# Two rings of PSUM banks by lifetime, and the last norm-sum matmul held back by one block

## The edit

The ring of eight banks (five while norm sums are built, which own banks 5 to 7) becomes two rings of four: banks 0 to 3 "short", for what is copied out at once, and 4 to 7 "long", for the operand that a deferred product reads. While norm sums are built they own the first two or three short banks; the remaining short banks and the four long ones, from the oldest on, form the working ring (five banks in pass 0, six in pass 1). The norm-sum matmuls are emitted with one held back, so that each comes after the matmuls of one more block; at the end of a phase all are emitted.

```diff
--- before.py
+++ after.py
@@ -376,17 +376,30 @@
         ALLST = [b for r in STAB for b in r] + [b for r in STFB for b in r] + [STPB]
         SSB = [P.buf(f"SS{n}") for n in range(9)]
 
-        state = {"bank": 0, "slot": 0, "rs": 0, "tt": 0, "ring": list(range(8)), "issued": 0}
-
-        def bank():
-            ring = state["ring"]
-            b = ring[state["bank"] % len(ring)]
-            state["bank"] += 1
+        state = {"slot": 0, "rs": 0, "tt": 0, "issued": 0, "sp": 0, "lp": 0, "dp": 0, "down": None}
+
+        SHORT = [0, 1, 2, 3]
+        LONG = [4, 5, 6, 7]
+
+        def bank(kind="short"):
+            if state["down"] is not None:
+                ring = state["down"]
+                b = ring[state["dp"] % len(ring)]
+                state["dp"] += 1
+            elif kind == "long":
+                b = LONG[state["lp"] % 4]
+                state["lp"] += 1
+            else:
+                b = SHORT[state["sp"] % 4]
+                state["sp"] += 1
             return PS[:, b, :], BANKB[b]
 
         def stats_begin(pi):
-            state["ring"] = [0, 1, 2, 3, 4]
-            return {"pend": [], "banks": {tbi: (PS[:, 5 + tbi, :], BANKB[5 + tbi]) for (tbi, _, _) in tblocks(pi)}}
+            tbs = tblocks(pi)
+            nst = len(tbs)
+            state["down"] = SHORT[nst:] + [LONG[(state["lp"] + i) % 4] for i in range(4)]
+            state["dp"] = 0
+            return {"pend": [], "banks": {tbi: (PS[:, SHORT[j], :], BANKB[SHORT[j]]) for j, (tbi, _, _) in enumerate(tbs)}}
 
         def stats_add(acc, c, tbi, t0, n, first, last):
             P.op("act", lambda e: e.activation(out=H[:, c, t0:t0 + n], in_=X[:, c, t0:t0 + n], func=AF.Square),
@@ -396,13 +409,15 @@
                                                                     start=first, stop=last),
                                             reads=[HB[c][tbi], C_ONES], writes=[bkb]))
 
-        def stats_flush(acc):
-            for f in acc["pend"]:
+        def stats_flush(acc, keep=1):
+            pend = acc["pend"]
+            n = max(0, len(pend) - keep)
+            for f in pend[:n]:
                 f()
-            acc["pend"] = []
+            acc["pend"] = pend[n:]
 
         def stats_end():
-            state["ring"] = list(range(8))
+            state["down"] = None
 
         def rsbuf():
             r = state["rs"] % 2
@@ -553,7 +568,7 @@
                             out=X[:, mo, t0:t0 + n], in0=bk[:, 0:n], in1=X[:, mo, t0:t0 + n], op=ALU.add),
                             reads=[bkb, XB[mo][tbi]], writes=[XB[mo][tbi]])
                         stats_add(acc, mo, tbi, t0, n, mo == 0, mo == KC - 1)
-            stats_flush(acc)
+            stats_flush(acc, keep=0)
             return acc
 
         def conv_tail(pi, tbi, t0, n, gi, w0, w1, ta, tab, tbb_ap, tbbb, extra_reads):
@@ -602,7 +617,7 @@
                     bcol = pvc(PV_FB + i * 22 + m)
                     for (tbi, t0, n) in tblocks(pi):
                         bg, bgb = bank()
-                        ba, bab = bank()
+                        ba, bab = bank("long")
                         for k in range(KC):
                             P.op("pe", lambda e, k=k, mm=mm, t0=t0, n=n, bg=bg, wv=wv: e.matmul(
                                 bg[:, 0:n], lhsT=wv[:, k, mm * 128:(mm + 1) * 128], rhs=H[:, k, t0:t0 + n],
@@ -668,7 +683,7 @@
                 halo_in(pi, gi, st_ap, stb)
                 w0, w1, w2 = (pvc(PV_AC + j * 24 + k * 8 + jc) for k in range(3))
                 for (tbi, t0, n) in tblocks(pi):
-                    banks = [bank() for _ in range(3)]
+                    banks = [bank(), bank(), bank("long")]
                     for k in range(KC):
                         for bi, (bk, bkb) in enumerate(banks):
                             P.op("pe", lambda e, k=k, bi=bi, t0=t0, n=n, bk=bk, wv=wv: e.matmul(
@@ -717,7 +732,7 @@
                 tbi = t0 // 512
                 halves = []
                 for h in range(2):
-                    bk, bkb = bank()
+                    bk, bkb = bank("short" if h == 0 else "long")
                     wv, wsb = wvs[h]
                     for k in range(KC):
                         P.op("pe", lambda e, k=k, t0=t0, bk=bk, wv=wv: e.matmul(
@@ -776,7 +791,7 @@
                             in0=bs[:, 0:n].rearrange("p (a t) -> p a t", a=nsub),
                             in1=bbv.unsqueeze(1).to_broadcast([128, nsub, 128]), op=ALU.add),
                             reads=[bsb, C_PBC], writes=[tab])
-                        bu, bub = bank()
+                        bu, bub = bank("long")
                         for k in range(KC):
                             P.op("pe", lambda e, k=k, d4=d4, t0=t0, n=n, bu=bu, wv=wv: e.matmul(
                                 bu[:, 0:n], lhsT=wv[:, k, d4 * 128:(d4 + 1) * 128], rhs=H[:, k, t0:t0 + n],
```

## What the kernel has to compute

```python
D_MODEL, DEPTH, D_FF = 1024, 4, 2816      # BATCH 8 x SEQ 2048; DEC_BATCH 128 x DEC_SEQ 8

def rmsnorm(x, g):
    y = x * lax.rsqrt(jnp.mean(x * x, axis=-1, keepdims=True) + EPS)
    return y * g

def short_conv_mixer(h, prev, w_in, w_conv, w_out):          # layers 0 and 3
    bg, cg, v = jnp.split(h @ w_in, 3, axis=-1)
    y, new_prev = causal_dwconv3(cg * v, prev, w_conv)
    return (bg * y) @ w_out, new_prev

def chunk_mlp_mixer(h, w_in, g_v, w_s, bias, w_out):         # layer 1
    u, v = jnp.split(h @ w_in, 2, axis=-1)
    v = rmsnorm(v, g_v)
    ...
    return (u * s) @ w_out, v

def pool_mixer(h, prev, start_pos, w_group, scale):          # layer 2: windows 2, 4, 8, 16
    ...
    d = (pooled - h).reshape(Bn, L, POOL_GROUPS, POOL_GROUP_DIM)
    y = jnp.einsum('blgc,gce->blge', d, w_group).reshape(Bn, L, D)
    return y * scale, xp[:, -POOL_STATE:]

def conv_ffn(h, prev, w_up, w_conv, b_conv, w_down):         # every layer
    g, a = jnp.split(h @ w_up, 2, axis=-1)
    gc, new_prev = causal_dwconv3(g, prev, w_conv)
    return (jax.nn.silu(gc + b_conv) * a) @ w_down, new_prev

# trunk: for each layer x = x + mixer(rmsnorm(x)); x = x + conv_ffn(rmsnorm(x)); then rmsnorm
```

## Where the time went without the edit

| | before |
|---|---|
| time, median of 3 (lowest) | 3166.46 us (3164.73) |
| the profiled execution: time, span | 3166.94 us, 3165.3 us |
| spans of the eight cores | 3156.1 to 3165.3 us |
| granted TensorE clock, mean of a core | 0.950 to 0.956 |
| TensorE matmul busy | 2789.7 us (88%) |
| VectorE, ScalarE, GpSimd busy | 1596.4 (50%), 1186.9 (37%), 205.9 us (7%) |
| share of the chain that ended last | PE 64%, DVE 16%, ACT 11%, issue 6% |

### Its profile

The page is one execution under the profiler, slowest core; times in us unless marked ns, Lnnn a source line. Parts: engine busy times, 40 slices in busy tenths (PEclk is TensorE's granted clock), DMA queues, the critical chain, the costliest instruction groups (busy, mean ns, idle before and its releaser), DMA issues.

```text
span 3165.3 us, 43781 instructions; the slowest of 8 cores (3156.1 to 3165.3 us)
## 1 busy us (share of the span) xinstructions
PE 2789.7 (88%) x14608; PEld 1304.2 (41%) x14608; DVE 1596.4 (50%) x2515; ACT 1186.9 (37%) x2679; POOL 205.9 (7%) x270
## 2 busy tenths in 40 slices
PE   4889998899946999888998799999999299999997
PEld 1434444444422445444444334444444134443443
DVE  2446625566258661545642546615662766255652
ACT  2236623266213661224641325512452055223541
POOL 0000000000033000000000000000000500000000
PEclk9999999999977999999999899999999699999999
DMA  6323333233321333332324543343343233443443
GB/s 156 65 43 67 59 59 71 54 61 58 54 43 27 67 55 60 57 54 52 66 51 81 139 77 67 68 83 57 67 76 66 46 63 68 74 70 71 81 83 90
DMA packets 43483, 214.05 MB, mean 68 GB/s; under 512 B 5376, under 2 KB 7552, under 8 KB 29056
## 3 DMA queue, kind: packets, MB, share of 16 engines
q0 software_dynamic: 29664, 185.61, 33.3%
q1 hardware_dynamic: 13600, 25.64, 2.4%
HBM read 384.54 MB, written 12.29 MB: 125 GB/s over the span
## 4 chain that ended last, share of the span: by engine, by line
PE 64%; DVE 16%; ACT 11%; issue 6%; SPq 2%; DMA 1%; DVEq 0%; ACTq 0%; POOL 0%; POOLq 0%
PE PS L648 20%; PE PS L607 11%; PE PS L610 11%; PE PS L674 11%; PE PS L548 5%; DVE RB L570 4%; DVE RB L572 4%; ACT RB L622 4%; PE PS L723 2%; PE PS L781 2%; PE PS L395 2%; DVE H L532 2%; ACT RB L630 1%; ACT H L392 1%; DVE RB L811 1%
## 5 line engine op out<-in xcount | busy, mean ns | idle before, releaser
L610 PE MATMUL PS<-H,WS 128*128 128x512 bf16 (+1 forms) x3520 | 1155.6, 349 | 22.6 <-DVE RA L632 22.6
L607 PE MATMUL PS<-H,WS 128*128 128x512 bf16 (+1 forms) x3520 | 1156.6, 349 | 18.9 <-DVE H L532 14.9
L648 PE MATMUL PS<-RA,WS 128*128 128x512 bf16 (+1 forms) x3520 | 673.4, 349 | 11.8 <-DVE RA L632 11.8
L570 DVE SCALAR_TENSOR_TENSOR RB<-RB,PV 128x512 f32<-128x512 f32 x520 | 349.0, 671 | 452.0 <-ACT RB L622 443.4
L392 ACT ACTIVATE H<-X 128x512 bf16<-128x512 f32 x320 | 178.6, 566 | 928.9 <-DVE X L652 585.3
L610 PEld LDWEIGHTS PS<-H,WS 128*128 128x128 bf16 x3520 | 344.7, 98 | 390.5 <-issue 79.3
L607 PEld LDWEIGHTS PS<-H,WS 128*128 128x128 bf16 x3520 | 344.6, 98 | 367.1 <-issue 64.1
L648 PEld LDWEIGHTS PS<-RA,WS 128*128 128x128 bf16 x3520 | 315.2, 98 | 349.0 <-issue 20.1
L620 ACT COPY RB<-PS 128x512 f32<-128x512 f32 (+1 forms) x440 | 230.3, 523 | 571.4 <-DVE RB L572 297.4
L674 PE MATMUL PS<-H,WS 128*128 128x512 bf16 (+1 forms) x1920 | 369.3, 355 | 61.6 <-DVE RA L700 30.9
L652 DVE TENSOR_TENSOR X<-PS,X 128x512 f32<-128x512 f32 x160 | 97.9, 612 | 568.7 <-PE PS L648 461.6
(11 more groups left out here) (75 smaller groups left out, 1128.2 us busy)
## 6 DMA issues: line engine op xcount, KB each, us to landing
WS<-wstream POOLq DMA_DIRECT2D x108, 1024.0 KB, 8.1
WS<-wstream POOLq DMA_DIRECT2D x64, 704.0 KB, 6.4
WS<-wstream POOLq DMA_DIRECT2D x32, 768.0 KB, 6.7
X<-xT SPq DMA_DIRECT2D x32, 256.0 KB, 7.0
yT<-X SPq DMA_DIRECT2D x32, 256.0 KB, 3.0
STF<-st_f SPq DMA_DIRECT2D x1, 1496.0 KB, 10.3
o_f<-STF SPq DMA_DIRECT2D x1, 1496.0 KB, 11.1
PBC<-pbc SPq DMA_DIRECT2D x1, 1024.0 KB, 16.6
```

Of the source, the lines that this page charges most:

```text
L570: P.op("dve", lambda e: e.scalar_tensor_tensor(out=b_, in0=g1, scalar=w1, in1=a_, op0=ALU.mult, op1=ALU.add), reads=[GB[gi], tab] + extra_ ...
L607: P.op("pe", lambda e, k=k, mm=mm, t0=t0, n=n, bg=bg, wv=wv: e.matmul(bg[:, 0:n], lhsT=wv[:, k, mm * 128:(mm + 1) * 128], rhs=H[:, k, t0:t ...
L610: P.op("pe", lambda e, k=k, mm=mm, t0=t0, n=n, ba=ba, wv=wv: e.matmul(ba[:, 0:n], lhsT=wv[:, k, 256 + mm * 128:256 + (mm + 1) * 128], rhs= ...
L648: P.op("pe", lambda e, m=m, t0=t0, n=n, bk=bk, wv=wv: e.matmul(bk[:, 0:n], lhsT=wv[:, m, :], rhs=INNER[:, m, t0:t0 + n], start=(m == 0), s ...
```

## Measured

Change in run time: -2.6%.

The changed kernel takes 0.9744 of the time before (95% interval 0.9731 to 0.9757), which on 3166 us is 3085 us: 81 us faster. The ratio compares undisturbed executions of both kernels; the median over all executions of the changed kernel, 3177.4 us, holds several in which one die ran at a lower clock.

What follows compares the result with a forecast made beforehand. The prediction took TensorE to bound the kernel and summed 31 us (deferral), 28 us (rings in the short convolution) and 8 us (down-projection start) to 67 us, less a few for reappearing waits: forecast 3104 us, range 3088 to 3130.

Steps and rivals of the forecast that it cites:

- 14 bank waits of the short convolution: Short convolution: 30.9 us of waits for banks held by the deferred product, ended by a long ring of four.
- The waits at the end of each phase: Norm-sum waits at the end of each phase: claimed to stay, since everything is flushed there; no size given.
- the up projection's: FFN up projection: 22.6 us of waits claimed to stay, each bank coming round after four blocks before and after.
- Waits are added to the end one for one: Wherever the change acts: TensorE, busy 88% of the span, has its waits added to the end one for one.
- 31 us for the deferral: Norm-sum matmuls held back by one: output projections 20 us, down projections 5 us, pooling perhaps 6 us, together 31 us.
- 28 us net for the short convolution: Short convolution's rings: 30.9 us of bank waits ended, 3 us perhaps given back by the short ring, net 28 us.
- 20 us for 21 places in the output projections: Three output projections, seven places each: norm-sum wait of 0.96 us behind a 128-column block goes, 20 us.
- 5 us for 28 places in the down projections: FFN down projections: norm-sum waits estimated at 0.2 us at 28 places go, 5 us.
- The short ring may give back 3 us: Short convolution: short ring comes round two blocks later, behind the 128-column block, perhaps losing 0.2 us each time, 3 us.
- strongest way to a slower kernel: Short convolution: ScalarE's copy and VectorE's product lag, costing 2 us at 80 blocks, time near 3250 us; slower given 0.04.
- The start of the down projection no longer lands on a bank of the last FFN block, 8 us: Start of the FFN down projection: no wait for a bank of the last FFN block, perhaps 8 of 11.8 us gained.
- Pooling: Pooling: holds back one of two norm-sum matmuls, gaining perhaps 6 us.

Runs made afterwards that it cites:

- the rings alone: The changed kernel with every norm-sum matmul emitted at once, nothing held back, so against the kernel before only the rings are new; ratio 0.9878, 39 us gained.
- the deferral alone: The kernel before with only the norm-sum matmul held back by one, banks as before; ratio 0.9868, 42 us gained.

## Looking back

### Why the prediction was right in kind and too small

The main cause of the 81 us: in the pass with 128-column blocks, TensorE lost two kinds of stop. It no longer waits for a PSUM bank that the short convolution's deferred product holds (39 us, measured with the rings alone), and it waits for norm sums 30 times instead of 85, over both passes (42 us, measured with the deferral alone). The two parts add up to 80 us; they do not depend on each other.

- **Where the gain lies: right.** The forecast named the norm-sum waits behind 128-column blocks and the 14 bank waits of the short convolution. Both went: 53.0 to 20.1 us of idle time, and 30.9 us to none. The waits at the end of each phase (1.51 us each in pass 1 before, 1.29 after) and the up projection's (22.6 and 19.5 us) all but stayed, as said.
- **"Waits are added to the end one for one": wrong, and this is the step that failed.** The forecast priced each wait by the profile's idle column, 31 us for the deferral and 28 us net for the short convolution; they measured 42 and 39. The two are 22 us short. The whole is only 14 short of the 67 us that the forecast added up, because 8 us in that sum for the down projections never came; that is luck, and the few us taken off for new waits, down to 62, made it worse. Two things are missing from the idle column.
- **First, 0.16 us hidden in every wait.** A 512-column matmul is drawn 0.38 us long, while in a run of them the next starts 0.22 us after it. A 128-column one is drawn 0.22 us long and the next starts 0.06 us after it, so eight of them, drawn as 0.61 us, which the forecast took for the cover, hold TensorE for 0.45 us. The idle time is counted from the drawn end, so a stop costs TensorE its idle time and 0.16 us more, which the page books as busy. One output tile of the short convolution (three blocks) took 14.0 us before and takes 11.7 us now; the 2.30 us are 2.14 us of idle and 0.16. Core 1 before, TensorE at the start of two such tiles (line 674 is the short convolution's projection):

```profile
110.38 11.86 PE L674 MATMUL PS<-H,WS 128*128 128x512 bf16 x72 [2.14 <-DVE RA L700]
...
124.38 1.89 PE L674 MATMUL PS<-H,WS 128*128 128x512 bf16 x8 [2.14 <-DVE RA L700]
```

After, where TensorE has no stop to show, ScalarE's copy of the same block in two tiles:

```profile
86.57 0.59 ACT L694 COPY RB<-PS 128x512 f32<-128x512 f32 x1 [2.92 <-PE PS L689]
...
98.27 0.59 ACT L694 COPY RB<-PS 128x512 f32<-128x512 f32 x1 [2.92 <-PE PS L689]
```

Over the deferral's 55 waits the hidden part is 9 us: 33.5 + 8.8 = 42.3 us, against 42 measured. That it comes out so closely is partly chance, since the sum leaves the clock out. The loops show the same price: three blocks of an output projection went from 5.57 to 4.39 us for 0.96 us of idle, those of a down projection from 11.62 to 11.21 us for 0.22. So the forecast's 20 us for 21 places in the output projections measured 24.6, and its 5 us for 28 places in the down projections, where the hidden part nearly doubles the price (28 x 0.41 makes 11), measured 13.5 (core 1, the deferral alone).
- **Second, stretches at half clock.** In the short convolution, where TensorE stood still 2.1 us in every 14, its granted clock fell from 2.4 to 1.2 GHz for 3.4 us at a time, once or twice in each such stage. Between cores of the kernel before, in the same stage, one more such stretch made the stage 1.7 us longer (114.7 against 116.4 us). The mean is 6.0 us at half clock in each of the two stages, which costs 3.0 us each. Without the waits, in four kernels, there is not one such stretch inside the stages, their first 10 us left out. Thus 30.9 us of idle, 14 x 0.16 = 2.2 us hidden and 6 us of clock make 39.1 us; the stages became 39.4 us shorter in the mean of eight cores. The Trainium skill, "TensorE: Matmul & The Clock Gate", section "A second HAM failure mode: psum-queue depth-cycling", says that very short idles between matmul groups that cycle through PSUM banks can make the clock swing between its two levels and cost throughput. By that, the trace agrees: 32 stages with bank waits have such stretches, 64 without have none.
- **"The short ring may give back 3 us": it gave back none.** The changed kernel has no wait of the short convolution on its two short banks; VectorE reads the second one in time even behind a 128-column block. The forecast's strongest way to a slower kernel, 2 us lost at each of 80 blocks because short banks are freed late, rested on the same release and did not occur.
- **"The start of the down projection no longer lands on a bank of the last FFN block, 8 us": wrong.** The working ring starts with a short bank, which I took to be free early. ScalarE can empty it only after VectorE's convolution of the block before, so TensorE still waits 9.7 us there instead of 11.8. With the ring started at the oldest long bank the wait fell to 1.8 us and core 1's span by another 12.3 us, of which the wait explains some 8.
- **What was not in the forecast: norm-sum banks at the start of the next stage.** They are the first banks of the short ring, and three stages of pass 0 now begin by waiting 7.0, 7.0 and 8.5 us for ScalarE to read one; before, one did (8.5 us). It costs less than it looks, since before TensorE crept through the first block of the up projection at the pace of VectorE's norm, a pair of matmuls every 0.66 us instead of 0.43: with the rings alone the output and up projection of layer 1 together took 236.0 us against 237.7 before. All that the rings do outside the short convolution sums to about nothing: the rings alone gain 39 us, and the two short-convolution stages alone account for it. How much of that sum is this start was not measured by itself.
- **Pooling** was sized at 6 us; its stages went from 25.6 and 17.3 us to 24.3 and 15.9, 2.7 us: too large.

The one run that came out smaller than my theory said is a warning on rings: with two rings in the short convolution only and the old ring of eight elsewhere, the kernel gained 30 us instead of 39, though the two stages gained 38. The waits for the first bank of the down projections grew from 11.8 to 19.1 us. By the code, the short convolution had moved the one counter from which the down projections' ring of five also takes its banks; without it they start on another bank. This was not tried by itself.

### What to carry to other kernels

Price a stop of the bounding engine by the period of the loop that contains it (here 14.0 us against 11.7), not by its idle column: the part of the last matmul that is drawn but would have been overlapped, and a clock that falls with repeated stops, come on top, here 8 us on 31 in one place and 9 on 33 in the other. Give banks that a deferred consumer holds a ring of their own, and let work that depends on a short block wait behind a longer one. Before calling a bank short-lived, look up what the instruction that empties it waits for; and check which bank each stage takes first, since a shared counter moves that with every change elsewhere.

The Trainium skill, "Perfetto Trace Analysis", section "Optimization Strategy", says that the same gap repeating on the engine that should be saturated can mean too few buffers for the next tile. The trace agrees in part: a gap of 2.14 us stood behind twelve of the sixteen 128-column blocks of the two short convolutions, and one of 2.2 and one of 3.0 us behind two more. But it went with another assignment of the same eight banks, so what was short here was not the number of banks but their order.

### What the runs showed of the hardware

Where TensorE stopped 2.1 us in every 14 us, its granted clock fell to 1.2 GHz now and then (3.4 to 10.2 us in a stage of 115 us, on every core of the two kernels with these stops). In the up projection of layer 0, with stops of 0.19 us in every 8 us and a single one of 1.7 us, it did not (clock 1.00 in the 180 us from 220 us on, before). After the new stop of 7.0 us at the start of an up projection the clock was at 1.2 GHz and the matmuls of the changed kernel followed each other every 0.43 us for about 5 us, twice the usual 0.22 us; before, behind a stop of 1.9 us at the same place, for about 3 us.
